# Page loads of a paged attention: ScalarE's share moved to GpSimd and SyncE, and the page numbers read in another order

### Which function is being tuned?

```python
def nsa_sample(h, mem_kv, pool_cmp, pool_slc, win_buf, page_table, ...):
    q, kv_cmp, kv_slc, kv_win, gates, qm = nsa_split(h @ w_in)
    ...
    o_cmp, p = cmp_attend(q, q_pos, ckv, slopes)
    tok = block_tokens(select_blocks(p, q_pos, total))
    tok_past = jnp.minimum(tok, past_len - 1)
    pages = page_table[bi, tok_past // PAGE_SIZE]
    kv_past = pool_slc[pages, tok_past % PAGE_SIZE, hi]
    kv_new = kv_slc[bi, jnp.clip(tok - past_len, 0, T - 1), hi]
    kv_sel = jnp.where((tok >= past_len)[..., None, None], kv_new, kv_past)
    o_slc = slc_attend(q, q_pos, tok, kv_sel, slopes)
    ...
    o = gate_merge(gates, o_cmp, o_slc, o_win, h.dtype)
# then: x = x + rmsnorm(concat(o, om) @ w_out), and the SwiGLU channel mixer
```

### What was edited?

ScalarE no longer issues page transfers. Of sequence 7, SyncE now loads pages 0 to 7 and GpSimd, behind sequence 6, pages 8 to 15, under a semaphore of its own for which TensorE waits too. Both of them read all 16 numbers of sequence 7. The reads of page numbers are placed differently: the key numbers of a chunk right before that chunk, and GpSimd's value numbers of sequences 0, 1 and 3 in one go after the last key chunk; SyncE reads those of 2 and 4 after issuing the window values, and those of 5 after the pages of 2.

```diff
-        vpage_loaded = [sem(f"value_pages{s}_loaded") for s in range(B)]
+        vpage_loaded = [sem(f"value_pages{s}_loaded") for s in range(B + 1)]
...
-        def load_key_pages(eng, c, parity, numbers):
-
+        def load_key_pages(eng, which, c, parity):
+
+            numbers = key_numbers(which, c, parity)
             if c >= 2:
                 banks.take(eng, ("sk", c - 2, H - 1))
...
-        def load_value_pages(eng, b, numbers, first=0, at_=None):
-            for n, r in enumerate(numbers):
-                a = 192 * (first + n)
-                eng.dma_start(VAL[b][:, a:a + 192], page(slcv_in, r)).then_inc(vpage_loaded[b if at_ is None else at_], 16)
+        def load_value_pages(eng, b, numbers, which=range(NPG), at_=None):
+            for n in which:
+                r = numbers[n]
+                eng.dma_start(VAL[b][:, 192 * n:192 * n + 192], page(slcv_in, r)).then_inc(vpage_loaded[b if at_ is None else at_], 16)
...  TensorE
-                    pe.wait_ge(vpage_loaded[b], 16 * NPG)
+                    pe.wait_ge(vpage_loaded[b], 16 * (NPG if b < B - 1 else NPG // 2))
+                if f:
+                    pe.wait_ge(vpage_loaded[B], 16 * NPG // 2)
...  ScalarE
-            values = value_numbers(ACTE, 7, 0, 12)
-            wait_value_slot(act, 7)
-            load_value_pages(act, 7, values)
             act.wait_ge(kv_stored, 16)
...  GpSimd
-            for c in range(2):
-                load_key_pages(pool, c, 1, key_numbers(POOL, c, 1))
-
-            keys = [key_numbers(POOL, c, 1) for c in range(2, 4)]
-            values = [value_numbers(POOL, 0)]
-            for c in range(2, 4):
-                load_key_pages(pool, c, 1, keys[c - 2])
-            values.append(value_numbers(POOL, 1))
-            wait_value_slot(pool, 0)
-            load_value_pages(pool, 0, values[0])
-            values.append(value_numbers(POOL, 3))
-            wait_value_slot(pool, 1)
-            load_value_pages(pool, 1, values[1])
-            wait_value_slot(pool, 3)
-            load_value_pages(pool, 3, values[2])
-            values.append(value_numbers(POOL, 6))
+            for c in range(4):
+                load_key_pages(pool, POOL, c, 1)
+
+            numbers = [value_numbers(POOL, b) for b in (0, 1, 3)]
+            for b, pages in zip((0, 1, 3), numbers):
+                wait_value_slot(pool, b)
+                load_value_pages(pool, b, pages)
+            numbers = value_numbers(POOL, 6)
             wait_value_slot(pool, 6)
-            load_value_pages(pool, 6, values[3])
+            load_value_pages(pool, 6, numbers)
+            numbers = value_numbers(POOL, 7)
+            wait_value_slot(pool, 7)
+            load_value_pages(pool, 7, numbers, range(NPG // 2, NPG), at_=B)
...  SyncE
-            for c in range(2):
-                load_key_pages(sp, c, 0, key_numbers(SP, c, 0))
+            load_key_pages(sp, SP, 0, 0)
+            load_key_pages(sp, SP, 1, 0)
...
-            keys = [key_numbers(SP, c, 0) for c in range(2, 4)]
-            values = {2: value_numbers(SP, 2)}
-            for c in range(2, 4):
-                load_key_pages(sp, c, 0, keys[c - 2])
-            values[4] = value_numbers(SP, 4)
+            load_key_pages(sp, SP, 2, 0)
+            load_key_pages(sp, SP, 3, 0)
             banks.take(sp, ("sk", 2, H - 1))
             sp.dma_start(AR[:, 0:6144], winv_in).then_inc(winv_loaded, 16)
-            values[5] = value_numbers(SP, 5)
-            for b in (2, 4, 5):
-                wait_value_slot(sp, b)
-                load_value_pages(sp, b, values[b])
-            values[7] = value_numbers(SP, 7, 12)
-            load_value_pages(sp, 7, values[7], first=12)
+            numbers = [value_numbers(SP, b) for b in (2, 4)]
+            wait_value_slot(sp, 2)
+            load_value_pages(sp, 2, numbers[0])
+            numbers.append(value_numbers(SP, 5))
+            wait_value_slot(sp, 4)
+            load_value_pages(sp, 4, numbers[1])
+            load_value_pages(sp, 5, numbers[2])
+            numbers = value_numbers(SP, 7)
+            load_value_pages(sp, 7, numbers, range(NPG // 2))
```

More of the change, by code:

```diff
@@ L17 @@
 AX_X = mybir.AxisListType.X
-SP, POOL, ACTE = mybir.EngineType.SP, mybir.EngineType.Pool, mybir.EngineType.Activation
+SP, POOL = mybir.EngineType.SP, mybir.EngineType.Pool
 P = 128
@@ L391, in key_numbers, with value_numbers @@
             return numbers
-        def value_numbers(which, b, first=0, end=NPG):
+        def value_numbers(which, b):
             numbers = []
-            for p0 in range(NPG * b + first, NPG * b + end, 4):
+            for p0 in range(NPG * b, NPG * b + NPG, 4):
                 numbers += nc.values_load_multi_w_load_instructions(PT[0:1, p0:p0 + 4], engines=[which], min_val=0,
```

### What does the profiler show before the change?

The page is one execution under the profiler, slowest core; times in us unless marked ns, Lnnn a source line. Parts: engine busy times, 40 slices in busy tenths (PEclk is TensorE's granted clock), DMA queues, the critical chain, the costliest instruction groups (busy, mean ns, idle before and its releaser), DMA issues.

```text
span 1132.5 us, 17040 instructions
## 1 busy us (share of the span) xinstructions
PE 1071.6 (95%) x6364; PEld 786.5 (69%) x6364; DVE 355.7 (31%) x849; ACT 201.2 (18%) x497; POOL 243.3 (21%) x314
## 2 busy tenths in 40 slices
PE   7899999999999999999999999895698999999996
PEld 5666666666777777777776777454676777777774
DVE  4729777532142111100023225885004211110002
ACT  3321000012231000000013223574012100001000
POOL 0706766641001011000000005266300111010000
PEclk9999999999999999999999999998798999999998
DMA  8918443330425656576343226379531533433431
GB/s 337 354 52 264 127 126 112 112 112 14 174 81 186 225 206 254 196 299 223 128 163 131 103 92 198 133 261 331 196 145 47 185 116 145 143 117 113 142 128 67
DMA packets 59407, 185.21 MB, mean 164 GB/s; under 512 B 8641, under 2 KB 39618, under 8 KB 48962
## 3 DMA queue, kind: packets, MB, share of 16 engines
q1 hardware_dynamic: 50882, 164.10, 41.5%
q0 software_dynamic: 6144, 12.59, 3.6%
q10 hardware_dynamic: 2304, 7.47, 1.8%
HBM read 180.36 MB, written 10.02 MB: 168 GB/s over the span
## 4 chain that ended last, share of the span: by engine, by line
PE 88%; issue 4%; DVE 4%; POOLq 1%; DMA 1%; POOL 1%; ACT 1%; DVEq 0%; SPq 0%
PE banks L746 30%; PE banks L512 15%; PE banks L786 15%; PE banks L718 15%; PE banks L539 2%; PE banks L687 1%; POOLq L396 1%; PE banks L585 1%; PE banks L1134 1%; PE banks L700 1%; PE banks L880 1%; PE banks L487 1%; PE banks L728 1%; DMA slabs<-in_w 1%; DVE rstd L1663 1%
## 5 line engine op out<-in xcount | busy, mean ns | idle before, releaser
L746 PE MATMUL banks<-normed,slabs 128*128 128x288 f32 x1408 | 345.1, 408 | 4.6 <-ACT normed L1243 4.6
L746 PEld LDWEIGHTS banks<-normed,slabs 128*128 128x128 f32 x1408 | 269.2, 191 | 80.1 <-issue 5.0
L786 PE MATMUL banks<-hidden,slabs 128*128 128x288 f32 x704 | 171.2, 406 | 1.5 <-issue 1.5
L718 PE MATMUL banks<-arena,phase 128*128 128x384 f32 x512 | 170.6, 490 | 0.0
L786 PEld LDWEIGHTS banks<-hidden,slabs 128*128 128x128 f32 x704 | 133.6, 190 | 39.1 <-issue 2.4
L718 PEld LDWEIGHTS banks<-arena,phase 128*128 128x128 f32 x512 | 95.6, 190 | 63.3 <-issue 0.2
L1558 POOL TENSOR_TENSOR projected<-projected,rstd 128x288 f32<-128x288 f32 x44 | 34.9, 793 | 426.5 <-ACT projected L1310 426.5
L512 PE MATMUL banks<-normed,slabs 128*128 128x288 f32 (+1 forms) x416 | 107.7, 411 | 1.2 <-ACT normed L1243 1.2
L512 PEld LDWEIGHTS banks<-normed,slabs 128*128 128x128 f32 (+1 forms) x416 | 75.5, 187 | 26.2 <-ACT normed L1243 3.2
L1655 DVE TENSOR_TENSOR normed<-normed 128x288 f32<-128x288 f32 x24 | 11.0, 459 | 199.0 <-ACT normed L1303 199.0
L1310 ACT ACTIVATE projected<-projected 128x288 f32<-128x288 f32 x44 | 19.5, 442 | 281.1 <-DVE projected L1702 281.1
(11 more groups left out here) (302 smaller groups left out, 1064.8 us busy)
## 6 DMA issues: line engine op xcount, KB each, us to landing
slabs<-in_wfi SPq DMA_DIRECT2D x44, 1024.0 KB, 4.9
slabs<-in_w SPq DMA_DIRECT2D x24, 1024.0 KB, 5.0
arena<-in_cmp SPq DMA_DIRECT2D x128, 192.0 KB, 2.8
slabs<-in_wfo SPq DMA_DIRECT2D x32, 704.0 KB, 4.0
arena<-in_slck POOLq DMA_DIRECT2D x64, 96.0 KB, 3.1
arena<-in_slck SPq DMA_DIRECT2D x64, 96.0 KB, 3.4
out_win_old<-in_winold SPq DMA_DIRECT2D x8, 762.0 KB, 6.4
arena<-in_slcv SPq DMA_DIRECT2D x48, 96.0 KB, 4.1
```

Of the source, the lines that this page charges most:

```text
L718: ins = nc.tensor.matmul(out.rearrange("p h (g s) -> p h g s", s=8), W1S[:, c, a, j, :], PG[b % 2][:, :, c * 8 + j, :, :].rearrange("p g h ...
L746: return nc.tensor.matmul(BK[2 * (u % SLOTS) + c][:, 0:T], wt[:, k, c * P:c * P + P], Hn[:, k, :], start=(k == 0), stop=(k == KC - 1), ski ...
L786: ins = nc.tensor.matmul(BK[b][:, 0:T], wt[:, k, :], HD[:, 11 * kh + k, :], start=(kh + k == 0), stop=(kh * 11 + k == 21))
```

### How long did it take before?

| | us |
|---|---|
| time, median of 3 executions | 1133.99 |
| lowest and highest | 1133.23 and 1134.15 |
| profiled execution, its own time | 1134.15 |
| profiled execution, span | 1132.5 |
| TensorE matmul busy | 1071.6 (95%) |
| VectorE busy | 355.7 (31%) |
| GpSimd busy | 243.3 (21%) |
| ScalarE busy | 201.2 (18%) |

### What was expected?

GpSimd's queue was taken as the path to the end; its reads and pages, 1.2 + 10 - 5.2 + 5.2 + 4.8 - 2.4, delay TensorE's second half by 13.6 us. Predicted 1147.2 us, range 1143.5 to 1151.0, slower by over 0.2% at 95%.

### Did it help?

Slower: a run takes 1.4% more time than it did.

| | before | after |
|---|---|---|
| median, us | 1133.61 | 1149.46 |
| profiled execution, its own time, us | 1134.15 | 1147.76 |
| profiled execution, span, us | 1132.5 | 1146.1 |

The ratio is 1.0138, with a 95% interval of 1.0117 to 1.0160: slower by 13 to 18 us. The profiled execution is the fastest of those after, so its span is 13.6 us longer while the medians stand 15.9 us apart. One of the four executions after took 3936.93 us and counts toward the 1149.46; the other three took 1147.76, 1148.85 and 1150.07, and their median is 15.2 us above the time before.

What follows compares the result with a forecast made beforehand.

Steps and rivals of the forecast that it cites:

- sum of +13.6 us: Start of TensorE's second half: 1.2 + 10 - 5.2 + 5.2 + 4.8 - 2.4 = +13.6 us later.
- GpSimd's queue is the path, and ScalarE's share was free: Before the change: TensorE waits 12.4 and 6.2 us for GpSimd-issued pages; ScalarE's 12 pages beside it cost nothing.
- The reads moved in front of the work, about +6 us: GpSimd ahead of sequence 6: +1.2 at key chunk 3, +10 before sequence 0, -5.2 after it; about 6 us later.
- A read and eight pages behind sequence 6, +7.6 us: GpSimd behind sequence 6: read 5.2 us, eight pages 4.8 us, shorter last landing -2.4 us.
- forecast 4.8: GpSimd behind sequence 6: issuing eight pages at 0.6 us each takes 4.8 us.
- forecast about 3: Last landing before TensorE's second half: eight pages alone land in about 3 us, against 5.4 in a crowded stretch.
- Nothing behind gives the time back: After the value matmuls: the output projection waits for their result, so none of the +13.6 us is recovered.
- put at 8.05 us: Second half of TensorE's value matmuls: takes its 8.05 us once started.
- Less traffic beside GpSimd's issues may save up to 1 us: GpSimd's page issues: less traffic may save up to 1 us, as one group took 10.9 us and not 9.4.
- the rival: GpSimd's reads overlap issues, pages land sooner, sequence 3's wait shrinks: near 1133.5 us; within 0.2% was given 3%.
- SyncE stays off the path: SyncE's value pages: it trades four pages for eight, but its last ones go out before GpSimd's.

### Why was the prediction right?

The prediction was 1147.2 us with a range of 1143.5 to 1151.0; measured were 1149.46. (Its sum of +13.6 us on the 1133.99 us of before would give 1147.6; it does not say where the other 0.4 went.) What caused the loss: TensorE's matmuls with the value pages wait for the pages that GpSimd issues, and the change put on GpSimd's queue two more reads of page numbers ahead of sequence 6, and one read and eight pages behind it. Each part costs by itself, and they add up: with sequence 7's pages given back to ScalarE the kernel took 1141.48 us, 7.7 more than before; with GpSimd's reads in the old order and the new division kept, 1141.67, 7.9 more. The sum of 15.6 lies in the interval of 13 to 18 us for both together. In the traces the second half of the value matmuls starts 6.4 and 8.4 us late in those two runs, each less what its execution had lost before the change acts, and 15.3 us late with both.

1. **GpSimd's queue is the path, and ScalarE's share was free.** Right. In the kernel before, both waits of the value matmuls ended with pages that GpSimd had issued. That it is the issuing engine's own work and not the transfers was shown by letting GpSimd read 8 instead of 16 numbers for sequence 7: the same bytes moved, and the second half of the matmuls started 2.5 us sooner, half of a read. That ScalarE's share cost nothing is shown by giving it back: what stood behind sequence 6 on GpSimd's queue was gone, and nothing came in its place.

2. **The reads moved in front of the work, about +6 us.** Right in kind, 1.4 us short: sequence 6 came 7.4 us late. Between key chunk 2 and sequence 6 GpSimd had three reads before, of 5.2 to 5.5 us each; it has five after. Two more make 10.3 us, less the 4.0 us of waiting ahead of chunk 3 which a read now fills: 6.3. Another 0.9 us is that chunk 2 itself was released later (727.91 against 726.99): the page scores ahead of it took 1.91 us in the chain of waits and not 1.12. In these two microseconds the granted clock was 0.97 before and 0.50 after, as the windows of before and after show, so this part is the clock and not a read; the groups of issues themselves account for the last 0.2.

```profile
725.20:727.20 2.00, 2.00 (x16) 0.95 (x18) 0.87 (x3) 2.00 (x10) 0.21 (x1) 0.97 0.00 0
725.20:727.20 2.00, 2.00 (x11) 0.28 (x10) 0.17 (x1) 2.00 (x9) 0.00 (x0) 0.50 0.00 0
```

TensorE had been partly idle ahead of them in both, busy for 4.55 of the 8 us from 716. The kernel before did three of its reads inside the 20.6 us in which GpSimd waited for chunk 2's place, where they cost nothing; the changed one does one there.

3. **A read and eight pages behind sequence 6, +7.6 us.** Right: 7.9 in the trace, as the second half started 15.3 us late (824.98 us against 809.67) and sequence 6 7.4. The pages took 4.68 us (forecast 4.8) and the last landing 2.37 us in place of 5.4 (forecast about 3, which rested on no row of the trace). The gap was 6.37 us and not 5.2: that group's first issue came 1.75 us after its register work where others needed 0.5. That is 1.2 us that no run explains; it came in all four traces that have this group.

4. **Nothing behind gives the time back.** Wrong for the profiled execution. The second half itself, put at 8.05 us, took 8.65: it began at a granted clock of 0.50 in both kernels, but after the change this lasted until past 830 us, over five microseconds of its work, and before until 814, over four. So the output projection started 15.9 us late, and yet the span grew by only 13.6. That this is the very number forecast for the start of the second half is luck: that start came 15.3 us late. The chain of waits gives the projection's length before and after:

```profile
820.63 32.97 PE banks L512 x128
```

```profile
836.53 31.28 PE banks L513 x128
```

The windows of the first microseconds of it, before and after (PE busy, PEld, DVE, ACT, POOL, granted clock, DMA share, GB/s):

```profile
821.00:824.00 3.00, 3.00 (x8) 2.12 (x7) 0.00 (x0) 0.00 (x0) 0.00 (x0) 0.50 0.96 401
```

```profile
836.00:840.00 4.00, 3.46 (x14) 2.77 (x15) 0.17 (x1) 0.00 (x0) 0.00 (x0) 1.00 0.96 403
```

Before, the projection began with three microseconds at a granted clock of 0.50, which is 1.2 of 2.4 GHz, after three in which TensorE was busy for 1.25 us; after, at 1.00 throughout. That is 1.7 us of the 2.3; another 0.5 is in the first 64 matmuls of the channel mixer behind it, 18.65 us before and 18.11 after. It is no property of the change: where the division alone, or GpSimd's reads alone, or SyncE's reads alone were put back, the projection took 32.97, 32.73 and 32.90 us, and where only GpSimd's last read was halved, 32.97. Two other executions of the changed kernel took 1148.85 and 1150.07 us, which fits an undiminished loss, but no trace shows it.

5. **Less traffic beside GpSimd's issues may save up to 1 us.** It saved nothing that can be seen. The three groups of sequences 0, 1 and 3 took 10.17, 10.09 and 8.66 us after; before, they took 9.38, 10.87 and 8.60 us, so the sums are 28.92 and 28.85. Nor did the rival come true, that the reads would overlap with the issues and the pages land so early that the loss vanished: the reads still stand as gaps of 15.44, 5.21 and 6.37 us between GpSimd's issues, and the wait for sequence 3 grew from 12.4 to 14.9 us.

6. **SyncE stays off the path.** Right as to the end, though its chunk 3 did land late: it held TensorE for 2.1 us in the page scores, and the chain of waits runs through SyncE for 12.0% of this stretch. That wait is hidden under GpSimd's queue: with SyncE's reads alone put back in the old order the wait went and the kernel took 1148.72 us against 1149.46, within the intervals.

The Trainium skill, page "DMA: Bandwidth & Descriptors", section "Issuing engines are not separate DMA queues", says that transfers started by ScalarE, SyncE or GpSimd share the same 16 DMA engines, and that starting them from several engines only saves the sequencer's time, "which is usually small relative to the DMA itself". No run here tests the first half by itself. The second holds for one page, which cost GpSimd 0.59 us of issue against a median landing of 2.8 us for the pages of sequence 6, but not for a group: issues come one after the other while landings overlap, so the 16 pages of sequence 6 cost GpSimd 9.7 us of issue and 5.2 us of reads, and the sum of such time on one engine set the end.

### What carries over to other kernels?

When loads need a register read first, lay the issuing engine's program out as a timeline, waits, reads and issues, and put the reads into waits that the engine has anyway; reads done "just in time" or in one go after the wait are paid in full if that engine's queue is what the consumer waits for. Before giving an idle engine's transfers to others, look whose pages end the consumer's wait: work added behind that last one is added to the end, here 11.0 us of read and issues less 3.0 us of a shorter last landing, while the idle engine's was free. A late load that shows in the chain of waits is worth nothing while a later wait of the same consumer covers it, as with SyncE's late keys here.

### What did the runs show of the hardware?

GpSimd needed 0.59 us for one issue of a 96 KB page and 5.2 us to bring 16 page numbers into registers (four table loads of 0.32 us each, and per number a register operation of 0.147 us and a check of 0.018, in all 3.9 us, with the rest between them), so reading the numbers costs more than half as much as issuing the transfers. One short low-clock stretch at the start of the output projection moved the time by 1.7 us, and it was there in five of the six profiled executions. Another, in a stretch that all these kernels share, made 16 matmuls take 5.76 and 7.07 us in two executions and 4.08 before, at a granted clock of 0.50 and not 1.00. Differences of 1 to 3 us between single executions should not be read as effects of a change, and an offset that is there ahead of the changed stretch has to be taken off before two traces are compared.
